# Keys in an even and an odd run of chunks for the attention logits, and row groups in turn in the first-order table products

### What does this kernel compute?

```python
def window_attention(q, k, v, sinks, bias):      # CHUNK = 64, WINDOW_CHUNKS = 2, 2 key heads, 4 query heads each
    ...
    kp = jnp.pad(k, pad).reshape(b, nc + WINDOW_CHUNKS - 1, CHUNK, N_KV_HEADS, HEAD_DIM)
    kb = jnp.concatenate([kp[:, i:i + nc] for i in range(WINDOW_CHUNKS)], axis=2)
    ...
    logits = jnp.einsum("bnqkgd,bnjkd->bnkgqj", qb, kb).astype(jnp.float32)
    ...

def s5_mixer(u, lam_re, lam_im, log_dt, b_re, b_im, c_re, c_im, d_skip, w_glu, b_glu):
    ...
    bb_re = coef_re[..., None] * br - coef_im[..., None] * bi
    bb_im = coef_re[..., None] * bi + coef_im[..., None] * br
    ...
    _, _, h_re, h_im = lax.associative_scan(combine, (a_re, a_im, bu_re, bu_im), axis=1)
    y = (jnp.einsum("bsgp,gcp->bsgc", h_re, c_re.astype(f32))
         - jnp.einsum("bsgp,gcp->bsgc", h_im, c_im.astype(f32))
         + d_skip.astype(f32).reshape(SSM_GROUPS, SSM_GROUP) * ug)
```

### What was edited?

The keys of a block lie in two runs, `kT[:, 0]` with the even chunks of the block and `kT[:, 1]` with the odd ones, 576 columns each; the last chunk of the block before lies at the end of the first run, just ahead of the second. An even chunk and the one before it are then two 64-column runs at a constant distance of 512 columns, an odd chunk and the one before it at 576, so each logits product takes 128 keys through an access pattern of 2 by 64: 8 products for a tile in place of 12. ScalarE's copies write and read the new places. In the first-order table products the loop over the two row groups becomes the innermost one, so they alternate; their number and sizes stay.

```diff
--- before.py
+++ after.py
@@ -122,7 +122,7 @@
         ybr_hi = at("ybr_hi", 144, [4, T], F32R)
         ybr_lo = at("ybr_lo", 112, [4, T], F32R)
         qT = at("qT", 128, [T // CH, 4, CH])
-        kT = at("kT", 144, [CH + T])
+        kT = at("kT", 144, [2, HALF + CH])
         v_odd = at("v_odd", 148.5, [TT, P])
         v_even = at("v_even", 152.5, [TT + 1, P])
         vT = at("vT", 96, [T])
@@ -1018,19 +1018,20 @@
                 def proj_out(n):
                     u, h = n // 2, n % 2
                     cols = slice(h * HALF, (h + 1) * HALF)
-                    dst = (qT[:, 8 * h:8 * h + 8, u, :] if u < 4 else kT[:, CH + h * HALF:CH + (h + 1) * HALF] if u == 4
+                    dst = (qT[:, 8 * h:8 * h + 8, u, :] if u < 4 else kT[:, :, 4 * h * CH:(4 * h + 4) * CH].rearrange("p b (i q) -> p b i q", q=CH) if u == 4
                            else vT[:, cols] if u == 5
                            else uT[:, u - 6, :].rearrange("p (t n) -> p n t", t=STEP)[:, h * NCH // 2:(h + 1) * NCH // 2, :])
                     act.wait_ge(*((s_used, blk * U_OUT + proj_unit(n) + 1) if h else (proj_done, blk * N_IN + u + 1)))
                     out = ps[:, proj_bank(n), :]
-                    src = (out.rearrange("p (a q) -> p a q", q=CH) if u < 4 else out if u < 6
+                    src = (out.rearrange("p (a q) -> p a q", q=CH) if u < 4
+                           else out.rearrange("p (i b q) -> p b i q", b=2, q=CH) if u == 4 else out if u < 6
                            else out.rearrange("p (n t) -> p n t", t=STEP))
                     copy(dst, src, proj_evac, 1)
                 if blk == 0:
                     act.wait_ge(chain_p, 3)
                 if blk:
                     act.wait_ge(step_ready, operands_by(blk - 1, STEPS - 1))
-                copy(kT[:, 0:CH], kprev[:, :])
+                copy(kT[:, 0, HALF:], kprev[:, :])
                 for n in (0, 2, 1) + tuple(range(3, 12)):
                     proj_out(n)
                     if n == 0:
@@ -1090,7 +1091,7 @@
                     copy(v_even[0:CH, 4 * j:4 * j + 4, :], src[0:CH])
                     order.mark(copy(v_even[CH:, 4 * j + 1:4 * j + 5, :], src[CH:]))
                 order.settle(act)
-                copy(kprev[:, :], kT[:, T:T + CH])
+                copy(kprev[:, :], kT[:, 1, HALF - CH:HALF])
                 copy(vprev[CH:, :], v_even[CH:, TT, :], kv_ready, 1)
 
                 def store_u(q):
@@ -2027,13 +2028,13 @@
                 for j in range(lo, hi):
                     if j >= 2:
                         pe.wait_ge(set_evac, 9 + j - 1)
-                    for g in range(2):
-                        rows = slice(SS * g, SS * g + SS)
-                        for q in range(4):
-                            p = 4 * j + q
-                            o = ps[0:SC, 4 + 2 * (j % 2) + g, q * P:(q + 1) * P]
-                            mm(o, bbr[rows, p, :], cpr[rows, p, 0:STEP, :].rearrange("p t c -> p (t c)"), start=True, stop=False)
-                            ins = mm(o, bbi[rows, p, :], cpi[rows, p, 0:STEP, :].rearrange("p t c -> p (t c)"), start=False, stop=True)
+                    for q in range(4):
+                        p = 4 * j + q
+                        for ri, (b_, c_) in enumerate(((bbr, cpr), (bbi, cpi))):
+                            for g in range(2):
+                                rows = slice(SS * g, SS * g + SS)
+                                ins = mm(ps[0:SC, 4 + 2 * (j % 2) + g, q * P:(q + 1) * P], b_[rows, p, :],
+                                         c_[rows, p, 0:STEP, :].rearrange("p t c -> p (t c)"), start=ri == 0, stop=ri == 1)
                     ins.then_inc(set_pe, 1)
 
             def turned(blk, h, k, q):
@@ -2157,18 +2158,16 @@
                 def qk(i):
                     if i >= 1:
                         pe.wait_ge(logits_read, blk * TT + i)
-                    now, before = CH + i * P, i * P
+                    chunk = slice(i * CH, (i + 1) * CH)
+                    keys = (kT[:, :, :].rearrange("p b n -> p (b n)")[:, 0:T].rearrange("p (b n) -> p b n", b=2), kT[:, :, :])
                     for pr in range(2):
                         for par in range(2):
                             for g in range(2):
                                 rows = slice(CH * g, CH * g + CH)
                                 lhs = qT[rows, 2 * i + par, 2 * pr:2 * pr + 2, :].rearrange("p a q -> p (a q)")
                                 c = par * 256 + pr * P
-                                if par:
-                                    ins = mm(ps[:, 4 + g, c:c + P], lhs, kT[rows, now:now + P], start=True, stop=True)
-                                else:
-                                    mm(ps[:, 4 + g, c:c + CH], lhs, kT[rows, now:now + CH], start=True, stop=True)
-                                    ins = mm(ps[:, 4 + g, c + CH:c + P], lhs, kT[rows, before:before + CH], start=True, stop=True)
+                                ins = mm(ps[:, 4 + g, c:c + P].rearrange("p (b q) -> p b q", b=2), lhs, keys[par][rows, :, chunk],
+                                         start=True, stop=True)
                     ins.then_inc(qk_done, 1)
 
                 def p_transposes(i):
```

### Where does the old version spend its time?

The page is one execution under the profiler, slowest core; times in us unless marked ns, Lnnn a source line. Parts: engine busy times, 40 slices in busy tenths (PEclk is TensorE's granted clock), DMA queues, the critical chain, the costliest instruction groups (busy, mean ns, idle before and its releaser), DMA issues.

```text
span 2449.8 us, 33368 instructions
## 1 busy us (share of the span) xinstructions
PE 2406.2 (98%) x11578; PEld 1972.8 (81%) x11578; DVE 1728.3 (71%) x2569; ACT 747.6 (31%) x1431; POOL 849.4 (35%) x689
## 2 busy tenths in 40 slices
PE   7999999999999999999999999999999999999997
PEld 6887778887788888878888877788878888888886
DVE  6964555646899999989750346455478888888896
ACT  4145114212333333332222441142233333333222
POOL 2421223440555555523232222235114333333221
PEclk9999999999999999999999999999999999999999
DMA  6266553441344334598522636535212222217963
GB/s 208 75 179 129 169 170 125 154 174 69 106 143 146 133 124 151 205 367 296 184 94 86 125 101 194 153 121 184 117 52 95 86 77 77 91 64 266 344 227 137
DMA packets 178279, 367.35 MB, mean 150 GB/s; under 512 B 22344, under 2 KB 60008, under 8 KB 178168
## 3 DMA queue, kind: packets, MB, share of 16 engines
q1 hardware_dynamic: 135568, 278.23, 34.9%
q10 hardware_dynamic: 42600, 87.64, 10.4%
HBM read 277.20 MB, written 88.60 MB: 149 GB/s over the span
## 4 chain that ended last, share of the span: by engine, by line
PE 93%; DVE 3%; DMA 2%; ACT 1%; issue 1%; SPq 0%; POOL 0%; DVEq 0%; POOLq 0%; ACTq 0%
PE ps L497 29%; PE ps L499 29%; PE ps L498 29%; PE ps L2240 1%; PE ps L2242 1%; PE ps L2222 1%; PE ps L2190 1%; PE ps L2179 1%; PE ps L2041 1%; DMA ff<-z 1%; PE ps L2091 0%; DVE act_lo L1852 0%; PE ps L2170 0%; DMA step_w<-tw 0%; PE ps L2168 0%
## 5 line engine op out<-in xcount | busy, mean ns | idle before, releaser
L844 POOL CAST slot_hi<-pair_raw 128x512 fp32r<-128x512 f32 x220 | 201.7, 924 | 394.8 <-PE ps L499 310.0
L497 PE MATMUL ps<-act_hi,w_hi 128*128 128x512 f32 x832 | 330.9, 398 | 0.0
L499 PE MATMUL ps<-act_hi,w_lo 128*128 128x512 f32 x832 | 324.6, 390 | 0.0
L498 PE MATMUL ps<-act_lo,w_hi 128*128 128x512 f32 x832 | 323.8, 389 | 0.0
L798 POOL CAST w_hi<-w_raw 128x1024 fp32r<-128x1024 f32 x72 | 77.3, 1074 | 657.9 <-PE ps L499 648.5
L497 PE MATMUL ps<-act_hi,slot_hi 128*128 128x512 f32 x704 | 274.3, 390 | 1.8 <-DVE pre L1805 1.5
L499 PE MATMUL ps<-act_hi,slot_lo 128*128 128x512 f32 x704 | 273.9, 389 | 0.0
L498 PE MATMUL ps<-act_lo,slot_hi 128*128 128x512 f32 x704 | 273.9, 389 | 0.0
L497 PE MATMUL ps<-act_hi 128*128 128x512 f32 x616 | 241.4, 392 | 5.3 <-DVE act_lo L1856 5.3
L498 PE MATMUL ps<-act_lo,act_hi 128*128 128x512 f32 x616 | 240.4, 390 | 0.0
L499 PE MATMUL ps<-act_hi,act_lo 128*128 128x512 f32 x616 | 240.3, 390 | 0.0
(11 more groups left out here) (324 smaller groups left out, 4932.3 us busy)
## 6 DMA issues: line engine op xcount, KB each, us to landing
w_raw<-in_wu SPq DMA_DIRECT2D x88, 512.0 KB, 3.6
pair_raw<-in_wu SPq DMA_DIRECT2D x88, 512.0 KB, 4.1
step_f<-ff SPq DMA_DIRECT2D x88, 512.0 KB, 5.2
ff<-z SPq DMA_DIRECT2D x44, 512.0 KB, 2.6
gates<-junk ACTq DMA_DIRECT2D x64, 256.0 KB, 2.1
sig<-gates ACTq DMA_DIRECT2D x32, 512.0 KB, 5.3
tbl_o<-tables ACTq DMA_DIRECT2D x32, 384.0 KB, 3.6
step_w<-in_wu SPq DMA_DIRECT2D x22, 512.0 KB, 6.0
```

The lines of the kernel that those rows point to most:

```text
L497: nc.tensor.matmul(out, lh, rh, start=first, stop=False, skip_group_check=onto)
L498: nc.tensor.matmul(out, lh, rl, start=False, stop=False, skip_group_check=onto)
L499: return nc.tensor.matmul(out, ll, rh, start=False, stop=last, skip_group_check=onto)
L844: nc.gpsimd.tensor_copy(slot_hi[j][:, :, :], src).then_inc(slot_half[KIND[j]], 1)
```

### What were the times without the change?

| | |
|---|---|
| median time of 3 runs | 2452.63 us (2452.57 to 2452.85) |
| span of the profiled execution, first to last instruction | 2449.8 us |
| TensorE matmuls busy | 2406.2 us, 98% of the span, 11578 entries |
| TensorE weight loads busy | 1972.8 us, 81% |
| VectorE, ScalarE, GpSimd busy | 71%, 31%, 35% |
| mean granted TensorE clock | 0.997 of full |
| share of TensorE in the chain that ended last | 93% |

### What was predicted before the run?

The prediction took TensorE to bound both places the change touches. From 2452.6 us it took 4.0 for the first-order products and 6.2 for the logits, giving 2442.4 us, range 2439.3 to 2446.

### Faster or slower?

Run time stayed within half a per cent, down by 0.47%.

| | before | after |
|---|---|---|
| median time | 2452.63 us (2452.07 to 2453.22, 5 runs) | 2440.8 us (2440.24 to 2442.07, 5 runs) |
| ratio after to before | | 0.9953, 95% interval 0.9942 to 0.9964 |
| span of the profiled execution | 2449.8 us | 2440.3 us |
| matmul entries | 11578 | 11450 |
| mean granted clock | 0.997 | 0.997 |

What follows compares the result with a forecast made beforehand.

Steps and rivals of the forecast that it cites:

- TensorE sets the end where the change acts: Up to 300 us TensorE's only wait after the opening is 0.2 us, so savings there move the end nearly one for one.
- The first-order products: First-order table products: alternating throughout, the 64 take 7.0 to 8.6 us instead of 11.6, saving 3.0 to 4.6, say 4.0.
- The logits: Logits of 16 tiles: two of six pairs of products go, 0.44 us of a tile, 7.1 us in all; 6.2 taken.
- the sentence that the products before already alternate: Logits: the 12 products of a tile, 1.64 us, were said to alternate already between the row groups.
- the step that follows: Logits: 128-key products stand 0.27 us apart, which by itself leaves a tile near 1.35 us, saving only 4.6; 6.2 taken.
- The case made for a slower kernel: Logits and first-order products: strided key reads or bank alternation stop overlap; 4.1 us more, 2456.7 us; chance of slower 0.02.
- The lower bound for the logits: Logits: 128-key products 0.27 us apart (162.80 to 163.07) would leave a tile near 1.35 us and save only 4.6 us.
- A 64-key product costs what a 128-key one does: Logits: weight loads go at four entries per 0.22 us whatever the width, so loads set the pace.
- TensorE does not wait for VectorE's logits: After the logits: VectorE gets its first logits half a microsecond sooner, and TensorE does not wait on it.
- both terms at their best: Whole kernel: first-order products and logits both save their most, given as the range's lower end, 2439.3 us.

Runs made afterwards that it cites:

- another kernel with the same logits: The changed kernel with each first-order product of 128 columns split into two of 64, row groups still in turn: 2442.06 us in one run.

### Why was the prediction right, and where one term was too small?

The main cause: products on 64 rows overlap when neighbours in the order use different row groups (partitions 0 to 63 and 64 to 127), and a product of these sizes then costs TensorE 0.11 us, where table products of one group behind each other cost 0.22 us each. The first-order products came to that by alternation; the logits got there by 8 products for 12 and, for a smaller part, by the order. Two stretches went from 5.81 to 3.60 us, 4.4 us in all, and 16 tiles from 1.64 to 1.10 us, 8.6 us in all. New waits took back 1.3 us in the profiled execution. That makes 11.7 us, and 11.8 were measured (2452.63 to 2440.8 us, ratio 0.9953, interval 0.9942 to 0.9964). The agreement to 0.1 us is chance, since another kernel with the same logits waited 0.5 us only. The forecast was 2442.4 us, within 2439.3 to 2446.

- TensorE sets the end where the change acts: right. With the first-order order alone changed the kernel took 4.7 us less (ratio 0.9982, interval 0.9972 to 0.9991), and its trace shows 4.4 us less in the two stretches. No wait behind them gave it back.
- The first-order products, forecast to save 3.0 to 4.6 us, say 4.0: right, 4.4. The forecast rested on the places of the trace before where the order passes from one group to the other: there four entries of a line took the 0.22 us that two take elsewhere. One could have thought of another cause, since the new order also parts the two products that add up in one place and changes the bank each time. With the bank changed each time and those two parted, but one row group done after the other, a stretch took 6.65 us, 0.22 us for a product. So without the other row group nothing overlaps; whether two groups overlap in one bank was not tried. The Trainium skill, in "TensorEngine Tiling (Array Packing)", section "Key Properties", says that different tiles can load weights and multiply in parallel; the traces agree, at 3.60 us for 5.81.
- The logits, forecast to save 6.2 us and at most 7.1: this term was too small. A tile fell by 0.54 us, 8.6 us in all. The step that failed is the sentence that the products before already alternate. The 128-key ones did; the 64-key ones stood as two of group 0 and then two of group 1. With the twelve products kept and only put fully in turn, a tile took 1.54 us for 1.64. That 0.10 us, 1.6 us over 16 tiles, is what the forecast left out; the remaining 0.44 us, four products at 0.11, is the figure that it had as its upper bound. From that bound, 7.1 us, it went down to 6.2 by the step that follows. The case made for a slower kernel, that strided key reads or the change of bank stop the two groups from overlapping, did not come about: the tile would have stayed above 1.7 us.
- The lower bound for the logits, from 0.27 us between the starts of two lines: wrong. Eight products in turn take 1.10 us with the way in and out, and two pairs of products fewer (eight in turn for twelve in turn) saved 0.44 us, 0.22 for a pair and not 0.27. One distance next to a change of order was read as a pace.
- A 64-key product costs what a 128-key one does, since the loads set the pace: right. Twelve products in turn took 0.44 us more than eight with the same keys, 0.11 us for each product, and all of them load 128 columns. Where the weights are 16 columns wide, the first-order products cut into halves of 64 columns took 3.68 us for a stretch that took 3.60 whole, so there splitting costs almost nothing and the streamed columns set the pace. The two cases differ in the columns of weights and so in the rows of output too, which no run tells apart. The Trainium skill, in "TensorE: Matmul & The Clock Gate", section "LDWEIGHTS (loading the stationary operand)", says that a load takes its time by the number of columns, not rows, at 1.2 columns a nanosecond. An estimate from that page of the Trainium skill is 107 ns for 128 columns and 13 for 16. The load entries of the traces last longer, 188 and 93 ns, but their difference of 95 ns is near the 94 of the estimate. The traces agree with the 107 ns as a pace if the loads of the two groups run side by side: in the logits a load comes every 55 ns, which is one every 110 ns for a group.
- TensorE does not wait for VectorE's logits: wrong by a little. TensorE now waits 1.3 us in three places for the probabilities, which it did nowhere in the trace before. Between a tile's logits and the transposes of its probabilities TensorE does the next tile's logits, and these are now 0.54 us shorter, so the transposes come closer behind. In the trace before, VectorE was done with the first tile only 0.22 us ahead of them; now TensorE waits 0.2 us there. At the first tile the chain runs through ScalarE's table load (1.28 us), its exponentials and VectorE's product of 1.24 us. With the keys and logits alone changed the wait was 1.4 us, and the kernel gained 6.8 us (ratio 0.9971, interval 0.9961 to 0.9982) of the 8.6 that the tiles gave.
- The two misses in size, 2.4 us too little for the logits and 1.3 us of waits not counted, partly cancel; the first-order term adds 0.4. So the total came out 1.6 us off. That it is no more is partly luck.
- The range from 2439.3 us is called both terms at their best. That best, 4.6 and 7.1 us, gives 2440.9 us, so the lower end stands 1.6 us lower than its working. The measured 2440.8 sits at that best end, and only the margin below it, which has no reason beside it, puts it well inside the range.

What the waits owe to slow stores of the gate halves was read from chains only, with a store of 12.16 us where keys and logits alone were changed and one of 10.08 us in the changed kernel, and was not tried.

### What carries over to other kernels?

For products on half of the rows, put neighbours in the order on different halves, each with its own bank as here, down to the innermost loop; a view that shows four entries in the time of two, where the order happens to cross, already tells the gain. Then ask of each product which is longer, its weight load or its stream: with 128 weight columns, 64 streamed columns cost as much as 128, so merge them through an access pattern; with 16 weight columns two products of 64 cost only 0.08 us more on a stretch of 3.60 than one of 128, so a merge brings next to nothing. And before a stage is shortened, look in the trace at how much slack the next handover has: here it was 0.22 us, and 0.54 were taken away.

### What did the runs show of the hardware?

- Half-size products of 64 rows, 16 weight columns and 64 streamed float32 columns go at four entries for 0.11 us, 28 ns an entry, when the row groups alternate: no floor of 55 ns on an entry shows.
- Crossing from one row group to the other lets more than the two neighbouring products overlap. In a long run of one group and then the other, eight entries around the crossing (142.47 to 142.92) went in 0.45 us, where eight elsewhere took 0.87.
- A key operand read as two runs of 64 columns, 512 or 576 columns apart, showed no extra time: 16 such entries took 1.10 us and 24 entries with adjacent keys 1.54 us, both with the way in and out, which fits 55 ns an entry for either.
- The granted clock of one half between the blocks, which began during a wait of 5.0 to 6.3 us, reached 3.4 us into TensorE's work in one execution and 6.1 in another. Estimated from products of 512 columns at 0.43 and 0.23 us, that moves the time by 1.3 us.
